# Hybrid retention and S5 trunk on eight cores: S5 tables, scan halves, last states and the next norm moved to other stages

## The edit

It moves work, and removes one memset, and computes the same.

A. **Setup and first norm.** DVE makes the last rope step, scales the first two x tiles (`dve_hb(0, 0)` and `(0, 1)`), then makes the far tables; the sum tables come in `dve_norm(0)`: two quarters ahead of tile 2, and the other twelve operations one for each tile from 2 to 13 (`SUMS_BY`). PE transposes the first two sum quarters after the taps and the others after tiles 8 and 14 of the first norm, ACT and POOL likewise (`act_sums`, `store_sums`). Setup buffers are laid out anew in memory, so that the four x buffers, `nmix` and `hT` no longer share all of it; x tiles 0 to 3 and `nmix` are loaded right after the parameters, `wv` after the last tap, `wu` after the last sum transposes.

B. **FFN, first half.** The last carry operations are made after tile 5 and no longer after 6; SP's store to `sx_s` comes after y of tile 4 and the load after y of tile 5 (before: both after y of tile 6).

C. **FFN, second half.** Column steps take seven scan operations and not six, so that carry steps start with fewer left; `act_fs` 4 to 7 come after tile 13.

D. **Next norm.** Squares, reciprocal roots and scaling of the next sequence's tiles 0 and 1 come at tiles 14 and 15 of the output projection, and PE's transposes of tile 0 inside its last step.

```diff
-ACROSS_AT = {0: 12, 1: 12, 7: 12, 8: 18}
-CARRY_AT = {3: 8, 4: 8, 5: 8, 6: 4, 9: 8, 10: 8, 11: 8, 12: 4}
+ACROSS_AT = {0: 12, 1: 12, 7: 12, 8: 12}
+CARRY_AT = {2: 6, 3: 8, 4: 8, 5: 6, 9: 7, 10: 7, 11: 7, 12: 7}
+SUMS_BY = [0, 12] + list(range(13, 25)) + [24] * 4
...
@@ setup, SP
-            sync.wait_ge(*c_dve["last"])
-            sync.wait_ge(*p_tap[31])
-            sync.wait_ge(*a_tap[31])
-            sync.wait_ge(*st_tap[0])
-            for i in range(2):
-                sync.wait_ge(*st_sum[i][2 + i])
-                sync.wait_ge(*st_far[i][2 + i])
-            sync.dma_start(out=cst_d, in_=ctab.bitcast(F32)).then_inc(*st_cst(0))
             sp_norm_ahead(sync, 0)
@@ sp_norm_ahead
             if s == 0:
+                sync.wait_ge(*c_dve["rope"])
+                sync.wait_ge(*c_act["XI", 3])
+                sync.dma_start(out=cst_d, in_=ctab.bitcast(F32)).then_inc(*st_cst(0))
                 sync.wait_ge(*cv_v[0])
+                sync.wait_ge(*p_tap[31])
             sync.dma_start(out=wv, in_=wI_unit(UNIT_V, 512)).then_inc(*l_wv(s))
@@ sp_norm, after the x tiles
+            if s == 0:
+                sync.wait_ge(*cv_u[0])
+                sync.wait_ge(*p_sT[3, 3])
+                sync.dma_start(out=wu, in_=wI_unit(UNIT_U, 512)).then_inc(*l_wu(s))
@@ sp_ffn
             for i in TILES[0]:
                 store_y(i)
-            if sc is not None:
-                sync.wait_ge(*v_scan[sc, 0, len(SCAN) - 1, 3])
-                sync.dma_start(out=sx_half(0), in_=ctab[:, 0:8192]...).then_inc(*st_sh(sc))
-                sync.wait_ge(*st_sh[sc])
-                sync.dma_start(out=ctab[:, 0:8192]..., in_=sx_half(1)).then_inc(*l_sh[1](sc))
+                if i == 4 and sc is not None:
+                    sync.wait_ge(*v_scan[sc, 0, len(SCAN) - 1, 3])
+                    sync.dma_start(out=sx_half(0), in_=ctab[:, 0:8192]...).then_inc(*st_sh(sc))
+                if i == 5 and sc is not None:
+                    sync.wait_ge(*st_sh[sc])
+                    sync.dma_start(out=ctab[:, 0:8192]..., in_=sx_half(1)).then_inc(*l_sh[1](sc))
@@ act_outproj
+                if s < NSEQ - 1 and i in (14, 15):
+                    act_sq(scalar, s + 1, i - 14)
@@ act_ffn
-                    if s < NSEQ - 1 and i == 14:
+                    if s < NSEQ - 1 and i == 13:
                         for m in range(4, 8):
                             act_fs(scalar, s + 1, m)
@@ dve_norm
+                if s == 0:
+                    for j in range(done, SUMS_BY[i]):
+                        dve_sums(vector, j)
+                    done = SUMS_BY[i]
@@ dve_ffn
-                    scan(1, "across", 6)
+                    scan(1, "across", 8 if u == LASTU else 7)
@@ pe_norm
+                if s == 0 and i in (8, 14):
+                    pe_sums(tensor, 2 if i == 8 else 3)
@@ pe_outproj
+                if i == 17 and s < NSEQ - 1:
+                    tensor.wait_ge(*v_x1[s, 14, 1])
+                    norm_transpose(tensor, s + 1, 0)
```

More of the change, by code:

```diff
@@ L692, in pool_program, with store_sums @@
                     rstd(gpsimd, a_ss2[s, i], g_rs2(s, i), 2, i)
-                if s < NSEQ - 1:
-                    for i in range(AHEAD):
-                        rstd(gpsimd, a_ss[s + 1, i], g_rs(s + 1, i), 0, i)
+                    if s < NSEQ - 1 and i >= 14:
+                        rstd(gpsimd, a_ss[s + 1, i - 14], g_rs(s + 1, i - 14), 0, i - 14)
             pool_ffn(gpsimd, NSEQ - 1)
+        def store_sums(gpsimd, q):
+            gpsimd.wait_ge(*a_sT[q, 3])
+            gpsimd.dma_start(out=s5sum[:, q * 4096:(q + 1) * 4096], in_=stgB[q % 2]).then_inc(*st_sum[q % 2](q))
         def rstd(gpsimd, squares, done, a, i):
@@ L824, in act_setup @@
                 scalar.activation(out=ta if k == "sin" else tb_, in_=ta if k == "sin" else tb_, func=AF.Sin, scale=SIN_SCALE).then_inc(*c_act(k))
[L825 to L830, removed]
+            for i in range(AHEAD):
+                act_sq(scalar, 0, i)
             for q in range(4):
@@ L840, in act_setup, with act_sums @@
                     scalar.activation(out=taps[0:16, g, :], in_=pbf(4 + g % 4)[0:16, 0:496], func=AF.Copy).then_inc(*a_tap(g))
+            act_sums(scalar, 0)
+            act_sums(scalar, 1)
+        def act_sums(scalar, q):
+            for b in range(4):
+                scalar.wait_ge(*p_sT[q, b])
+                if q >= 2 and b == 0:
+                    scalar.wait_ge(*st_sum[q % 2][q - 2])
+                scalar.activation(out=stgB[q % 2][:, b * 1024:(b + 1) * 1024], in_=pbb(4 + b), func=AF.Copy).then_inc(*a_sT(q, b))
         def act_sq(scalar, s, i):
@@ L846, in act_sq @@
             elif s > 0:
+                scalar.wait_ge(*a_ss2[s - 1, 14])
+            if s > 0 and i == 1:
                 scalar.wait_ge(*a_ss2[s - 1, 15])
@@ L1208, in dve_s5_weights @@
             p0, p1 = v4(prod[0]), v4(prod[1])
[L1209 to L1219, removed]
             dve_rope_last(vector)
+            for i in range(AHEAD):
+                dve_hb(vector, 0, i)
             vector.wait_ge(*c_et["C", 1, 1])
@@ L1489, in pe_setup @@
         def pe_setup(tensor):
[L1490 to L1498, removed]
-                    inst.then_inc(*p_sT(q, b))
             tensor.wait_ge(*c_dve["lag0"])
@@ L1515, in pe_setup, with pe_sums, norm_transpose @@
                 tensor.matmul(out[:, 240:256], lhsT=identf[0:16, 0:16], rhs=diagD[0:16, g, :], start=False, stop=True).then_inc(*p_tap(g))
+            pe_sums(tensor, 0)
+            pe_sums(tensor, 1)
+        def pe_sums(tensor, q):
+            tensor.wait_ge(*c_dve["B", q])
+            for b in range(4):
+                if q > 0:
+                    tensor.wait_ge(*a_sT[q - 1, b])
+                else:
+                    tensor.wait_ge(*a_tap[28 + b])
+                for m in range(8):
+                    gg, r, kh = m // 4, (m // 2) % 2, m % 2
+                    c0 = (b * 2 + gg) * 256 + kh * 128
+                    inst = tensor.transpose(out=pbb(4 + b)[:, m * 128:(m + 1) * 128], in_=FB[q % 2][:, r, c0:c0 + 128], identity=ident)
+                inst.then_inc(*p_sT(q, b))
+        def norm_transpose(tensor, s, i):
+            tensor.wait_ge(*v_hb[s, i])
+            if i >= 2:
+                tensor.wait_ge(*done_by(a_hT, v_hT, i)[s, i - 2])
+            for kt in range(8):
+                inst = tensor.transpose(out=pbb(i % 2)[:, kt * 128:(kt + 1) * 128], in_=hbs[i % 2][:, kt * 128:(kt + 1) * 128], identity=ident)
+            inst.then_inc(*p_tr(s, i))
         def pe_norm(tensor, s):
```

114 lines of the change are left out of this document (72 added, 42 removed).

## The program it belongs to

```python
def _trunk(x, ...):                       # 24 sequences of 2048 x 1024, one layer
    h = _rms_norm(x, norm_mix)
    q, k, v, g, u = split(h @ w_in)       # 4 retention heads of 128; u: 32 S5 groups of 16 channels
    ret = _retention(q, k, v, g, gn_gain) # both directions, rotary positions, decay by head
    ssm = _s5(u, ...)                     # both directions; x[t] = a x[t-1] + B u[t], y = C x; gelu, GLU
    x = x + concatenate([ret, ssm]) @ w_out
    h = _rms_norm(x, norm_ffn)
    z = h @ w_up                          # 1024 -> 2 * 2816
    z = conv3(z) * conv_w + conv_b        # centred, depthwise
    val, gate = split(z)
    x = x + (gelu(gate) * val) @ w_down
    return _rms_norm(x, norm_final)
```

## Where the time went without the edit

| what | us |
|---|---|
| median of 3 runs (lowest, highest) | 2844.24 (2839.46, 2847.82) |
| the profiled execution's own time | 2833.25 |
| its span on the slowest core (6) | 2831.7 |
| spans of the other cores | 2817.6 to 2831.5 |
| PE busy in the span | 2403.7 (85%) |
| DVE, ACT, POOL busy | 1826.8, 1275.8, 868.1 |
| mean granted TensorE clock, cores | 0.944 to 0.954 |

### Profiler output for the unedited kernel

How to read it: one execution, slowest core, us unless ns; L and a number is a source line. 1 busy time by engine, 2 the same in 40 slices (tenths; PEclk the granted TensorE clock), 3 DMA queues, 4 the chain that set the end, 5 groups by cost and what they waited for, 6 DMA issues and landing times.

```text
span 2831.7 us, 39627 instructions; the slowest of 8 cores (2817.6 to 2831.7 us)
## 1 busy us (share of the span) xinstructions
PE 2403.7 (85%) x12713; PEld 1204.4 (43%) x12936; DVE 1826.8 (65%) x2338; ACT 1275.8 (45%) x1929; POOL 868.1 (31%) x975
## 2 busy tenths in 40 slices
PE   0185867596998999899897997999899899999998
PEld 0142533253644444344454544444344454444443
DVE  6964699554546796697455455796697456764762
ACT  1244344654456553254355456552354355542541
POOL 4002066422166332233122066332233122321330
PEclk9797988798999999999998999999999999999999
DMA  9147767567454632323588412722423573423212
GB/s 91 59 98 209 134 75 76 133 189 253 146 127 98 229 117 75 149 75 119 174 282 274 169 38 94 230 75 75 153 85 120 186 253 130 161 75 119 75 45 97
DMA packets 126056, 379.68 MB, mean 134 GB/s; under 512 B 20928, under 2 KB 59456, under 8 KB 110016
## 3 DMA queue, kind: packets, MB, share of 16 engines
q1 hardware_dynamic: 86320, 343.07, 36.6%
q0 software_dynamic: 39536, 34.07, 9.8%
HBM read 311.32 MB, written 119.26 MB: 152 GB/s over the span
## 4 chain that ended last, share of the span: by engine, by line
PE 71%; DVE 11%; DMA 7%; issue 5%; ACT 5%; POOL 1%; DVEq 0%; SPq 0%; ACTq 0%; POOLq 0%; another core or an unknown queue 0%
PE ph L1825 30%; PE ph L1806 15%; PE ph L1628 5%; PE ph L1767 4%; PE ph L1571 3%; DVE big L1179 3%; PE ph L1538 2%; DMA x_s<-big 2%; ACT big L909 1%; DMA big<-wU_s 1%; PE ph L1750 1%; DMA big<-x 1%; PE ph L1511 1%; PE ph L1512 1%; PE ph L1589 1%
## 5 line engine op out<-in xcount | busy, mean ns | idle before, releaser
L1825 PE MATMUL ph<-big 128*128 128x512 bf16 x4139 | 918.0, 382 | 34.8 <-DMA big<-wU_s 28.9
L1825 PEld LDWEIGHTS ph<-big 128*128 128x128 bf16 x4224 | 415.1, 98 | 536.5 <-issue 45.0
L1806 PE MATMUL ph<-big 128*128 128x512 bf16 x2070 | 454.6, 379 | 2.2
L1455 DVE SCALAR_TENSOR_TENSOR big<-ph,big 128x1023 f32<-128x1023 f32 x264 | 338.3, 1281 | 138.3 <-ACT big L1027 74.2
L1806 PEld LDWEIGHTS ph<-big 128*128 128x128 bf16 x2112 | 206.7, 98 | 249.1
L1628 PE MATMUL ph<-big 128*128 128x512 bf16 x1119 | 278.9, 393 | 18.8 <-DVE big L1310 15.9
L778 POOL TENSOR_TENSOR big<-big 128x1023 bf16<-128x1023 f32 x66 | 155.8, 2361 | 322.4 <-ACT big L1002 322.4
L701 POOL TENSOR_SCALAR big<-big 128x1 f32<-128x1 f32 x144 | 43.9, 305 | 648.7 <-ACT big L1009 379.8
L742 POOL TENSOR_TENSOR big<-big 128x512 bf16<-128x512 f32 x96 | 129.3, 1347 | 313.0 <-DVE big L1310 312.5
L1009 ACT ACTIVATE big<-big 128x1024 bf16<-128x1024 f32 x48 | 50.7, 1057 | 352.7 <-DVE big L1438 352.7
L1767 PE MATMUL ph<-big 128*128 128x512 bf16 x747 | 176.5, 388 | 4.9 <-DVE big L1389 3.7
(11 more groups left out here) (192 smaller groups left out, 3457.1 us busy)
## 6 DMA issues: line engine op xcount, KB each, us to landing
big<-wU_s SPq DMA_DIRECT2D x66, 1024.0 KB, 4.9
big<-x SPq DMA_DIRECT2D x96, 512.0 KB, 7.6
x_s<-big SPq DMA_DIRECT2D x48, 512.0 KB, 5.4
big<-x_s SPq DMA_DIRECT2D x48, 512.0 KB, 3.8
y<-big SPq DMA_DIRECT2D x48, 512.0 KB, 2.6
big<-wD_s SPq DMA_DIRECT2D x3, 5632.0 KB, 24.0
big<-s5sum_s SPq DMA_DIRECT2D x6, 2048.0 KB, 14.2
big<-s5far_s SPq DMA_DIRECT2D x6, 2048.0 KB, 13.8
```

What stands on the lines that cost most here:

```text
L1455: vector.scalar_tensor_tensor(out=A_[:, vg, p + 1:p + 1 + n], in0=z[:, 0:n], scalar=cw[:, ch, 0:1], in1=A_[:, vg, p + 1:p + 1 + n], op0=AL ...
L1806: inst = tensor.matmul(pbf(down_bank(i) + hf), lhsT=lhsT, rhs=wdn[:, c, hf * 512:(hf + 1) * 512], start=c == 0, stop=c == NCT - 1)
L1825: inst = tensor.matmul(ph[u % 2 * 2 + vg][:, hf * 512:(hf + 1) * 512], lhsT=wup[n % NWU][:, kt, vg, (c % 2) * 128:(c % 2 + 1) * 128], rhs= ...
```

## Forecast, written ahead of the run

Matmuls (chain 71% PE) were taken to set most of the time, so moves pay only where PE waits; -45 - 13 - 18 - 2 + 1 = -77 from 2833.25 gives 2756, plus 11 for the median 2767, range 2747 to 2792.

## Measured

The kernel now needs 2.6% less time.

The change takes 2771.31 us (median of 4 runs, 2767.16 to 2808.61) against 2843.89 before: ratio 0.9738, 95% interval 0.9711 to 0.9764. The profiled execution took 2767.58, its span is 2766.0 on core 2.

What follows compares the result with a forecast made beforehand.

Steps and rivals of the forecast that it cites:

- A: Setup and first norm: far tables first, sum operations spread over the norm's tiles, u starts at 241; -45 us.
- B: FFN first half: scan states stored and loaded earlier, so no load stands right ahead of the up weights; -13 us.
- C: FFN second half: earlier last states let `ub_s` and last y tiles land sooner for the S5 output; -18 us.
- D: Next norm: first squares and scales leave the sequence's start, but ACT then waits for x tile 4; -2 us.
- R1: Rival for DMA: transfers hardly queue behind one another, so B is -26 and the time 2754; chance 0.15.
- R2: Rival for middle stages: y and weights shift with the store, B 0 and C -10, time 2789; chance 0.13.
- E: Scan in column steps: one or two small operations more in a step where DVE has slack; +1 us.
- R3: Rival: first norm bound by its chain through five engines, A only -25, time 2787; chance 0.09.
- R4: Rival: TensorE's clock falls to its lower level in the sparser first norm and stays, +68, 2912; chance 0.03.

Runs made afterwards that it cites:

- e4: The changed kernel with the last twelve sum operations made from tile 2 to 10 and the last quarter's steps after tiles 11 and 12; ratio 0.9737 to the kernel before.
- e5: e4 with ACT's squares of tiles 10 and 13 and POOL's roots ahead of the quarters' copies and stores; ratio 0.9744 to the kernel before.
- e7: The changed kernel with SP's store and load of scan states back after y of tile 6, scan still early; 2784.3 us, ratio 0.9820.
- e3: The changed kernel with pair 13's up weights issued ahead of the store of y of tile 6, sequences 0 and 1; 2756.5 us, ratio 0.9718.
- e8: The changed kernel with last states 4 to 7 on ACT back after tile 14 instead of 13; 2784.0 us, ratio 0.9810.
- e1: The changed kernel with the next norm's early squares, roots, scales and transposes put back behind the output projection; 2756.3 us, ratio 0.9721.
- e2: The changed kernel with x tiles 4 and 5 loaded ahead of the last h2 store and u weights after x tile 15; 2749.1 us, ratio 0.9696.
- e10: e2's load order with the next norm's early operations also undone, on the changed kernel; 2761.2 us, ratio 0.9732.

## Review

### Why the prediction came out as it did

- **A (-45, measured -40.9): right in its mechanism, 4 too large.** Every time up to tile 2 came within 1 us (far tables 79.8 and 79.6, sums 137.6 and 137.5, tile 2 173.6 and 173.6). The term that was mis-sized is the end: the working has the sum operations done at 228.1 and 13 from there to u; on core 2 they ended at 228.9 and 15.7 passed to 244.6. A quarter's copies were costed as 5 in a row; they also stand on ACT ahead of the last tiles' copies, for which PE waits (e4, e5). On cores 2 and 6 another 1.0 to 1.2 of the end was the wait for `wu`.
- **B (-13, measured -15.2): right.** The prediction had y of tile 6 take 11.75 behind the load (measured 11.95), the weights issued 20.4 after the first `down` ended (19.5) and landed 26.9 after it (27.1). That the landing fits so well is in part luck: the weights left 0.9 sooner and took 7.58, not 6.5. e7 shows that the order does it, e3 that y in the queue is the rest. R1 and R2 fall.
- **C (-18, measured -18.3 in its stretch): right.** Against `down`, `ub_s` is issued 9.5 earlier, and the first copy and with it the fifth bank start 9.3 earlier, where 9.4 was expected. The prediction had y of the last tiles hold that copy still; what holds it is now DVE's last scale, so the fit to 0.1 is luck. The give-back, taken as 1, was about 2 in e8.
- **D (-2, measured +4.7): wrong.** The step that failed is that what D moves could only help or do nothing, with ends 0 and -5. It named the landing of x tile 4, behind the last h2 store and `wu`, correctly, but put no price on what D's operations delay. The next tiles' scale stands ahead of the last h2 tile on DVE and their squares ahead of its copy on ACT, so that the h2 store left 8.0 after the output projection's end on every core and no longer 7.1 and 7.4 (means at the two boundaries). Tile 4 itself was issued sooner on most cores, and its square started 1.0 and 0.7 later. e1 takes the loss away, e2 turns it into a gain, e10 shows that neither half gains alone. That the h2 tile's delay makes tile 4 late was not separated from the rest of the queue, and of the stretches' 2.6 and 2.1 the part behind that square was not traced.
- **E (+1):** nothing to see. The first halves' column steps differ by less than 0.5. The second halves', which take seven scan operations, last 145.1 and 145.0 in e3, as long as FFN 2's, which take none.
- **R3** (chain of the first norm) falls: -40.9 and not -25. **R4** falls for the first norm, u and heads, as the windows of core 2 show (answers to the earlier trace rows):

```profile
174.00:245.00 71.00, 47.55 (x299) 25.41 (x303) 54.12 (x42) 31.72 (x49) 22.85 (x31) 0.86 0.37 118
245.00:288.00 43.00, 40.12 (x317) 28.92 (x319) 18.58 (x30) 17.19 (x31) 0.00 (x0) 1.00 1.02 205
288.00:521.00 233.00, 154.13 (x779) 73.83 (x790) 195.82 (x291) 108.65 (x179) 134.13 (x101) 0.83 0.57 92
521.00:641.00 120.00, 114.12 (x614) 60.74 (x624) 48.97 (x62) 55.95 (x79) 22.05 (x41) 0.80 0.70 215
```

The sparser first norm was granted 0.86 and not 0.92, and u had 1.00 at once. The last row is the next section's.

The sum: -40.9 - 15.2 - 18.3 + 4.7 = -69.7, where -77 was forecast; the 4 of A and the 7 of D are most of what is off, and B's 2 go the other way. The ratio's -74.5 (67 to 82) cannot tell the two apart. That the forecast of 2767 lies only 4 from the median is in part luck: for the profiled execution the working gives 2756, and 2767.58 was measured, 11 more; but the median was put 11 above that execution, and it stood 3.7 above.

### What to carry to other kernels

Before work is moved ahead, ask what stands behind it on each engine it passes, and whether the transfer that it is meant to feed can be issued any earlier: D paid only once the load it frees stood ahead in the queue. In a single queue, order small stores behind the load that an engine waits for: here a 0.5 MB store behind a 2 MB load took 11.95, and the page's median for such stores is 2.8. Where a stage is filled with work of another, its end is what to look at: with two squares moved ahead of the last pieces' copies, e5 won 4.8 over e4.

### What was not expected of the hardware

The first S5 output and output projection took 120 and 118 us on cores 2 and 3 and 106 to 108 on the six others, in the same execution. Core 2's row above has PE busy 114.12 of 120 at a granted clock of 0.80; core 0 does the same work in less:

```profile
523.00:629.00 106.00, 98.00 (x622) 55.29 (x623) 52.41 (x61) 55.24 (x79) 23.15 (x41) 0.95 0.73 242
```

Before the change core 6 was the long one there (115). From 560 to 600 us cores 2 and 3 were granted 0.81 and the six others 1.00; sixteen matmuls of the output projection took 4.38 us on core 2 and 3.62 on core 0. That stretch, and not the moved work, made core 2 the slowest core; what lowers the clock there was not found.
